# Encoder block on eight cores: normalised input transposed by DMA with the norm weight in the row scaling, gate tiles requested one by one, five gate staging buffers

**Profile.** One profiled execution on the slowest core, in us unless ns is written; L12 is line 12 of the kernel. 1 busy time (PEld: TensorE's weight loads), 2 busy tenths in 40 slices (PEclk: granted clock), 3 DMA queues, 4 the chain that ended last, 5 costly groups with the idle time before them and its releaser, 6 DMA issues.

```text
span 2393.0 us, 55541 instructions; the slowest of 8 cores (2369.0 to 2393.0 us)
## 1 busy us (share of the span) xinstructions
PE 2299.3 (96%) x16750; PEld 1199.4 (50%) x17044; DVE 1091.7 (46%) x2218; ACT 1371.9 (57%) x2421; POOL 498.6 (21%) x710
## 2 busy tenths in 40 slices
PE   5999999999999999999999899999998999999998
PEld 3555444544545555555555455555554555555443
DVE  3434211132544564465445544554555455646542
ACT  2333266765567666766576566766675567675111
POOL 2112011112321321133012301340133012311200
PEclk9999999999999999999999999999999999999999
DMA  9899466668899564366335633563356335535353
GB/s 195 162 189 182 99 215 167 184 170 225 222 200 190 186 220 132 100 199 216 111 109 181 242 108 105 189 235 118 107 184 222 111 113 190 213 112 193 132 190 106
DMA packets 153378, 402.56 MB, mean 168 GB/s; under 512 B 16288, under 2 KB 58528, under 8 KB 151056
## 3 DMA queue, kind: packets, MB, share of 16 engines
q1 hardware_dynamic: 107136, 308.49, 39.4%
q0 software_dynamic: 45968, 90.51, 18.8%
HBM read 362.20 MB, written 88.64 MB: 188 GB/s over the span
## 4 chain that ended last, share of the span: by engine, by line
PE 90%; DMA 4%; issue 2%; DVE 2%; ACT 1%; POOL 0%; SPq 0%; ACTq 0%; DVEq 0%; POOLq 0%
PE psf L1410 25%; PE psf L1306 14%; PE psf L1425 12%; PE psf L1361 8%; PE psf L1271 7%; PE psf L1389 4%; PE psf L1373 4%; PE psf L1198 2%; PE psf L1222 2%; PE psf L1225 2%; PE psf L1210 2%; DMA sgG<-g_scr 2%; PE psf L1319 1%; DMA g_scr<-gst 1%; PE psf L1282 1%
## 5 line engine op out<-in xcount | busy, mean ns | idle before, releaser
L1503 ACT ACTIVATE Pt<-psf,cst 128x512 bf16<-128x512 f32 x1160 | 716.9, 691 | 251.8 <-PE psf L1306 170.5
L1410 PE MATMUL psf<-mT,Wr 128*128 128x512 bf16 x2696 | 639.1, 379 | 12.8 <-issue 4.2
L1410 PEld LDWEIGHTS psf<-mT,Wr 128*128 128x128 bf16 x2816 | 255.6, 98 | 317.5 <-issue 57.6
L1306 PEld LDWEIGHTS psf<-kvv,Pt 128*128 128x128 bf16 x5664 | 351.0, 98 | 122.7 <-issue 55.0
L1306 PE MATMUL psf<-kvv,Pt 128*128 128x129 bf16 x5664 | 409.4, 221 | 2.4 <-DVE acc L1667 1.4
L1506 ACT ACTIVATE Pt<-psf 128x512 bf16<-128x512 f32 x444 | 247.1, 600 | 149.5 <-DVE psf L1635 67.7
L1425 PE MATMUL psf<-Wr,hidT 128*128 128x512 bf16 x1345 | 320.3, 379 | 6.8 <-DVE h L1757 1.7
L1635 DVE SCALAR_TENSOR_TENSOR psf<-wtab,psf 128x512 f32<-128x512 f32 x256 | 163.8, 690 | 170.8 <-PE psf L1271 170.4
L1361 PE MATMUL psf<-Zt,Wg 128*128 128x512 bf16 x988 | 233.4, 383 | 6.0 <-ACT gst L1521 3.8
L1271 PE MATMUL psf<-qn,kvk 64*128 64x512 bf16 x708 | 215.8, 382 | 7.8 <-ACT gst L1521 3.5
L1271 PE MATMUL psf<-qs,kvk 64*128 64x512 bf16 x708 | 215.8, 382 | 7.7 <-DVE sgG L1723 7.6
(11 more groups left out here) (128 smaller groups left out, 2287.5 us busy)
## 6 DMA issues: line engine op xcount, KB each, us to landing
Wr<-w_scr SPq DMA_DIRECT2D x316, 512.0 KB, 4.7
g_scr<-gst SPq DMA_DIRECT2D x128, 256.0 KB, 4.3
sgG<-g_scr SPq DMA_DIRECT2D x56, 512.0 KB, 9.9
w_scr<-w_units POOLq DMA_DIRECT2D x40, 512.0 KB, 17.4
kvv<-v_scr POOLq DMA_DIRECT2D x16, 1032.0 KB, 7.2
xt<-x SPq DMA_DIRECT2D x32, 512.0 KB, 9.9
kvk<-k_scr POOLq DMA_DIRECT2D x32, 512.0 KB, 5.9
h<-x SPq DMA_DIRECT2D x32, 512.0 KB, 7.5
```

The lines of the kernel that those rows point to most:

```text
L1306: ins = pe.matmul(PS3[:, 4 + qb // 2, at:at + 129], lhsT=pt[:, qb * 128:(qb + 1) * 128], rhs=va, start=(x["first"] and qb in (0, 2)), stop ...
L1410: ins = pe.matmul(bank(rbank(name)), lhsT=w[:, c * 256 + f % 2 * 128:c * 256 + (f % 2 + 1) * 128], rhs=mT[:, c, :], start=(c == 0), stop=( ...
L1503: act.activation(out=Pt[u["e"] % NPT][:, :], in_=sbank(u), func=AF.Exp, scale=0.125, bias=cst[:, col:col + 1]).then_inc(a_p, 1)
```

**Old kernel.**

| | us |
|---|---|
| median of 3 runs (2391.01 to 2485.22) | 2396.62 |
| the profiled execution: its time / its span | 2394.58 / 2393.0 |
| TensorE matmuls busy | 2299.3 (96%) |
| ScalarE busy | 1371.9 (57%) |
| VectorE busy | 1091.7 (46%) |
| GpSimd busy | 498.6 (21%) |
| first K projection (L1198) starts at, by the chain of waits | 28.69 |
| TensorE busy in 45 to 95 / 95 to 140 / 140 to 190 / 190 to 240 | 49.66 / 44.68 / 49.68 / 49.68 |
| share of the DMA engines in the same four stretches | 0.84 / 0.88 / 0.87 / 1.08 |
| TensorE busy in 500 to 1000 / 1000 to 1500 / 1500 to 2000 | 486.12 / 481.83 / 482.48 |

**Reference program.**

```python
h = concat([meta (16 rows), x (4096 rows)])                    # D_MODEL = 1024
z = rms_norm(h, norm_mix)                                      # y = h * rsqrt(mean(h*h) + eps) * norm_mix
proj = z @ w_in                                                # q, k, v of branches A and B, two gates
y_a = differential_attention(qa, ka, va, ...)                  # 4 heads, all keys, ALiBi bias
y_b = windowed_gqa(qb, kb, vb, sink)                           # 8 heads, window 128
merged = sigmoid(ga) * (y_a @ w_branch_a) + sigmoid(gb) * (y_b @ w_branch_b)
h = h + merged @ w_out
h = h + swiglu(rms_norm(h, norm_ffn), w_ff_gate, w_ff_up, w_ff_down)
out = rms_norm(h, norm_final)[:, 16:]
```

**Modification.** The norm weight is now loaded spread over all partitions (512 KB, into `gfin`, which later takes the final norm's weight), and the row scaling multiplies by it. The blocks 1 to 32 are written into `Zt` by transposing DMAs that SyncE issues; only the 16 meta rows still go through TensorE. `Y` takes the gate tiles in the order 0, 1, 7, 2, ..., 6. The requests for tiles 2 to 6 follow the last uses inside `dn`, one at a time. There are five `gst` buffers instead of four. The scheduler's estimates follow.

```diff
+GATED = (0, 1, 7, 2, 3, 4, 5, 6)
+NG = 5
-    for f in range(8):
+    for f in GATED:
         for br in range(2):
             yield "Y", T, f, br
@@ scheduler
-                            rd["sg", T + 1, f] = rd["job"] + 3.0 + 3.0 * (f - 1)
+                            rd["sg", T + 1, f] = rd["job"] + 1.0 + 2.5 * (f - 1)
+        elif k == "lx":
+            return ("dn", st[1] - 1, 1, 3, 5) in done
@@ program_tensor
-                pe.wait_ge(v_xs, kb + 1)
-                if kb >= 2:
-                    pe.wait_ge(v_zh, kb - 1)
-                for c in range(8):
-                    ins = pe.transpose(out=pv[:, c, 0:rows], in_=xs[kb % 2][:rows, c * 128:(c + 1) * 128],
-                                       identity=ident[:rows, :rows])
-                ins.then_inc(t_tr, 1)
+                if arg == 0:
+                    ...
             if kind == "K" and i == 0:
-                pe.wait_ge(v_zh, 5 + 4 * t)
+                for n in range(4):
+                    pe.wait_ge(d_zt[n], 16 * (t + 1))
@@ program_vector
-            if kb >= 2:
-                ve.wait_ge(t_tr, kb - 1)
-            ve.tensor_scalar(out=xs[kb % 2][:rows, :], in0=xt[kb % 4][:rows, :], scalar1=stt[:rows, 4 + kb % 4, 0:1],
-                             scalar2=None, op0=ALU.mult).then_inc(v_xs, 1)
+            if kb == 2:
+                ve.wait_ge(t_tr, 1)
+            elif kb > 2:
+                ve.wait_ge(d_zt[(kb - 3) % 4], 16 * ((kb - 3) // 4 + 1))
+            ve.scalar_tensor_tensor(out=xs[kb % 2][:rows, :], in0=xt[kb % 4][:rows, :], scalar=stt[:rows, 4 + kb % 4, 0:1],
+                                    in1=gfin[:rows, :], op0=ALU.mult, op1=ALU.mult).then_inc(v_xs, 1)
...
-                    ve.tensor_tensor(out=Zt[(kb - 1) // 4][:, :, (kb - 1) % 4 * 128:((kb - 1) % 4 + 1) * 128],
-                                     in0=pv[:, :, 0:rows], in1=gmix[:, :].unsqueeze(2).broadcast_to([128, 8, rows]),
-                                     op=ALU.mult).then_inc(v_zh, 1)
@@ program_sync
         load_block(1)
+        sp.dma_start(out=gfin[:], in_=n_mix.partition_broadcast(128)).then_inc(d_mix, 16)
         sp.dma_start(out=ident[:], in_=ident_d).then_inc(d_id, 16)
         load_block(2)
-        sp.dma_start(out=gmix[:], in_=n_mix).then_inc(d_gmix, 16)
         load_block(3)
         load_block(4)
...
             if what == "turn":
+                if arg > 0:
+                    sp.wait_ge(v_xs, arg + 1)
+                    sp.dma_start_transpose(out=Zt[(arg - 1) // 4][:, :, (arg - 1) % 4 * 128:((arg - 1) % 4 + 1) * 128],
+                                           in_=xs[arg % 2][:]).then_inc(d_zt[(arg - 1) % 4], 16)
                 if 5 <= arg + 4 < 33:
                     load_block(arg + 4)
...
-            if k == "dn" and st[2:] == (1, 3, 5) and st[1] < 6:
-                sp.wait_ge(t_job, ring[st[:4]]["j"] + 1)
-                for f in range(2, 7):
-                    load_gates(st[1] + 1, f)
             for u in units_done(st):
+                if st[0] == "dn" and st[4] < 5:
+                    nu += 1
+                    sp.wait_ge(t_u, nu)
+                else:
+                    sp.wait_ge(t_job, ring[ring_job(st)[0]]["j"] + 1)
+                if st[0] == "dn" and st[2:4] == (1, 3) and st[4] < 5 and st[1] < 6:
+                    load_gates(st[1] + 1, 2 + st[4])
                 if unit_at[u] + NW < len(unit_at):
...
                     load_unit(unit_at[u] + NW)
```

More of the change, by code:

```diff
@@ L657, in may @@
                 return False
-            return st[1] == 0 or ("Y", st[1] - 1, 7, 1) in done
+            return st[1] == 0 or ("Y", st[1] - 1, GATED[-1], 1) in done
+        elif k == "lx":
+            return ("dn", st[1] - 1, 1, 3, 5) in done
         elif k == "Y":
@@ L909, in build_nc @@
     w_gates = din("w_gates", [4, 8, 128, 512])
-    n_mix = din("norm_mix", [128, 8])
+    n_mix = din("norm_mix", [D])
     n_ffn = din("norm_ffn", [128, 8])
@@ L941, in build_nc @@
     cst = A.alloc("cst", [128, 288], F32)
-    gmix = A.alloc("gmix", [128, 8], F32)
     gffn = A.alloc("gffn", [128, 8], F32)
@@ L1002, in build_nc @@
     gst_at = G.off
-    gst = [G.alloc("gst", [128, 512], F32) for _ in range(4)]
+    gst = [G.alloc("gst", [128, 512], F32) for _ in range(NG)]
     Z = Arena(nc, gst_at, G.off)
@@ L1047, in sem @@
         return nc.alloc_semaphore(name)
-    d_id, d_gmix, d_slots, d_const, v_lam, a_lam, v_chain, p_ones = sem("d_id"), sem("d_gmix"), sem("d_slots"), sem("d_const"), sem("v_lam"), sem("a_lam"), sem("v_chain"), sem("p_ones")
+    d_id, d_mix, d_fin, d_slots, d_const, v_lam, a_lam, v_chain, p_ones = sem("d_id"), sem("d_mix"), sem("d_fin"), sem("d_slots"), sem("d_const"), sem("v_lam"), sem("a_lam"), sem("v_chain"), sem("p_ones")
     d_xt = [sem(f"d_xt{i}") for i in range(4)]
-    a_sq, p_rs, v_xs, t_tr, v_zh = sem("a_sq"), sem("p_rs"), sem("v_xs"), sem("t_tr"), sem("v_zh")
+    d_zt = [sem(f"d_zt{i}") for i in range(4)]
+    a_sq, p_rs, v_xs, t_tr, v_zm = sem("a_sq"), sem("p_rs"), sem("v_xs"), sem("t_tr"), sem("v_zm")
     p_half, p_chain = sem("p_half"), sem("p_chain")
@@ L1063, in build_nc @@
     a_seed = sem("a_seed")
-    d_gst = [sem(f"d_gst{i}") for i in range(4)]
+    d_gst = [sem(f"d_gst{i}") for i in range(NG)]
     d_w, t_u = [sem(f"d_w{i}") for i in range(NW)], sem("t_u")
@@ L1078, in build_nc @@
     first_seed = [st[1] for st in steps if st[0] == "seed" and st[1]["br"] == "B"][0]
-    NCONST = 9
+    NCONST = 8
     GLAST = ring["G", 7, 7, 1]["j"]
@@ L1145, in units_done @@
     def units_done(st):
-        if st[0] == "Y" and st[2] in (3, 7):
+        if st[0] == "Y" and st[2] in (3, GATED[-1]):
             return [unit(st[1], "Y", st[2], st[3])]
@@ L1162, in program_tensor @@
             if what == "turn":
-                kb = arg
-                rows = block_rows(kb)
-                pv = bankb(6 + kb % 2).rearrange("p (c t) -> p c t", t=128)
-                pe.wait_ge(v_xs, kb + 1)
-                if kb >= 2:
-                    pe.wait_ge(v_zh, kb - 1)
-                for c in range(8):
-                    ins = pe.transpose(out=pv[:, c, 0:rows], in_=xs[kb % 2][:rows, c * 128:(c + 1) * 128],
-                                       identity=ident[:rows, :rows])
-                ins.then_inc(t_tr, 1)
+                if arg == 0:
+                    pv = bankb(6).rearrange("p (c t) -> p c t", t=128)
+                    pe.wait_ge(v_xs, 1)
+                    for c in range(8):
+                        ins = pe.transpose(out=pv[:, c, 0:16], in_=xs[0][:16, c * 128:(c + 1) * 128], identity=ident[:16, :16])
+                    ins.then_inc(t_tr, 1)
                 continue
@@ L1176, in program_tensor @@
             if kind == "K" and i == 0:
-                pe.wait_ge(v_zh, 5 + 4 * t)
+                for n in range(4):
+                    pe.wait_ge(d_zt[n], 16 * (t + 1))
+            if kind == "Km" and i == 0:
+                pe.wait_ge(v_zm, 1)
             if t == 0 and kind not in seen:
@@ L1228, in program_tensor @@
         pe.wait_ge(d_wg, 64)
-        pe.wait_ge(v_zh, 33)
         def bank_free(behind):
@@ L1518, in program_scalar @@
                 g = 2 * q + br
-                if g >= 4:
-                    act.wait_ge(d_gst[g % 4], 16 * (g // 4))
-                act.activation(out=gst[g % 4][:, :], in_=bank(rbank(st[:4])), func=AF.Tanh, scale=0.5).then_inc(a_free, 1)
+                if g >= NG:
+                    act.wait_ge(d_gst[g % NG], 16 * (g // NG))
+                act.activation(out=gst[g % NG][:, :], in_=bank(rbank(st[:4])), func=AF.Tanh, scale=0.5).then_inc(a_free, 1)
             elif k == "sq":
@@ L1559, in norm_in @@
             ve.wait_ge(p_rs, kb + 1)
-            if kb >= 2:
-                ve.wait_ge(t_tr, kb - 1)
-            ve.tensor_scalar(out=xs[kb % 2][:rows, :], in0=xt[kb % 4][:rows, :], scalar1=stt[:rows, 4 + kb % 4, 0:1],
-                             scalar2=None, op0=ALU.mult).then_inc(v_xs, 1)
+            if kb == 2:
[4 more added lines that the diff above has]
+                                    in1=gfin[:rows, :], op0=ALU.mult, op1=ALU.mult).then_inc(v_xs, 1)
+        ve.wait_ge(d_mix, 16)
         norm_in(0)
-        ve.wait_ge(d_gmix, 16)
         ve.wait_ge(p_ones, 4)
@@ L1572, in program_vector @@
                     norm_in(kb + 1)
-                rows = block_rows(kb)
-                pv = bankb(6 + kb % 2).rearrange("p (c t) -> p c t", t=128)
-                ve.wait_ge(t_tr, kb + 1)
                 if kb == 0:
+                    pv = bankb(6).rearrange("p (c t) -> p c t", t=128)
+                    ve.wait_ge(t_tr, 1)
                     for r in range(8):
[L1578 to L1581, removed]
-                    ve.tensor_tensor(out=Zt[(kb - 1) // 4][:, :, (kb - 1) % 4 * 128:((kb - 1) % 4 + 1) * 128],
-                                     in0=pv[:, :, 0:rows], in1=gmix[:, :].unsqueeze(2).broadcast_to([128, 8, rows]),
-                                     op=ALU.mult).then_inc(v_zh, 1)
```

(31 more changed lines are left out.)

**After the run.** New time over old: 1.020, so slower.

The changed kernel took 2442.88 us (median of 4 runs) against 2396.39 us before, a ratio of 1.020 with a 95% interval of 1.0183 to 1.0218, some 46 us slower. The forecast was 2392 us, 2372 to 2430, so the time lies above its range; whether the loss is over 2% the interval leaves open. Some executions run at a lower granted clock on the cores of a die and last longer (2595.31 us in one of the four here); ratios and profiles are of the others, of which the kernels with moved casts and with the opening on TensorE have only one each, so no ratio is given for them.

A forecast was written before the change was run, and what follows sets the result against it. TensorE was taken to set the pace, so only its work or waits could win. Transposes -12.6, gates -9, landings +10 and the opening +7 gave -4.6 us, or 2392 us, range 2372 to 2430.

The forecast's parts named there:

- What is removed: Transposes on TensorE: the 28 turns of eight after the opening, at 0.45 us each, give 12.6 us.
- The gates: In the merge, waits of 15.1 us about halve with earlier requests; the fifth buffer saves one or two: together 9 us.
- The landing of a transposing DMA: First stage, last block of a tile: 8 us to land against 6.9 us, about 1.5 us wait at seven tiles, 10 us.
- two stores, landing after 6.3 and 6.6 us: Smaller transfers from the same queue, cited from the earlier profile before estimating 8 us for a transposing one.
- The opening: Before the first keys: a landing of about 6 us plus 2 us of loads, less some 1.2 us eviction, 7 us more.
- the 2 us that were put down for later loads: In the opening: the 512 KB norm weight load stands ahead of blocks 2 to 4; 2 us of later loads.
- strongest adverse way: First stage: transposing DMAs of 12 us each make 48 us a tile instead of 33, about 2510 us; no own chance.

**Why the prediction was wrong.**

The main cause of the slowdown is that a turned block now arrives by DMA, and these DMAs land 9 to 19 us after they are issued where they run beside GpSimd's casting copies. The DMA engines were 0.84 to 1.08 busy from 45 to 240 us before anything was added. TensorE waited 80.9 us for them ahead of key projections, and the first stage ended 62.6 us later. Two experiments carry this. With the casting copies taken out of the later part of the stage, no key group after 141 us waited any more, and a tile took 31.14 us instead of 32.93 before the change. With the transposing DMAs replaced by plain copies of the same 256-byte pieces (the blocks then stay unturned), the kernel was still 1.7% slower than before. So the loss comes from the place and the pieces, and hardly from the transposing.

Point by point:

- **What is removed.** The forecast took 28 x 0.45 = 12.6 us of transposes off TensorE. That is right: with the casting copies out of the way a tile is 32.93 - 31.14 = 1.8 us shorter, four turns of 0.45.
- **The gates.** The forecast gave 9 us for the earlier requests, the new order and the fifth buffer. The direction was right and the size too small. With the gate part alone the kernel took 2378.24 us, a ratio of 0.9933 (0.9916 to 0.995), and the span behind the first stage was 17 to 19 us shorter. The waits for gates went from 15.1 to 1.2 us, where half had been expected, and TensorE's waits for an eviction of gates from 7.3 us to 3.6. In the changed kernel this part was won in full, and hid 17 us of the first stage's loss.
- **The landing of a transposing DMA: the step that failed.** The forecast called it 8 us, "so about 1.5 us of wait at each of seven tiles, 10 us". The median was even lower, 5.6 us, but it is the late ones that TensorE meets: 11.65, 8.69, 18.01 and 16.15 us on the chain, 39.0 us of wait in four tiles and none in the other three. The estimate was taken from two stores, landing after 6.3 and 6.6 us and called smaller, of which one has 512 KB, twice the size. By their access patterns their pieces are 512 bytes (256 of them) and 4,096 bytes (128 of them), while these DMAs move in 1,024 pieces of 256 bytes. It also took a median where the worst landings count. In 2,048-byte pieces, the same 256 KB requested at the same points (again unturned) brought the kernel's ratio from 1.020 down to 1.006, and the late waits from 39.0 us to 23.2.
- **The opening.** The forecast had 7 us and the trace has 25.0: two landings in series took 15.5 and 19.1 us beside the weight casts, where one of 6 us was assumed. With 2,048-byte copies they took 6.8 and 7.4 us. With the four opening blocks left to TensorE, keys started at 27.5 us with the spread norm weight still loaded first, so the 2 us that were put down for later loads did not show. Yet the kernel gained only about 10 us, as the next DMAs met the same weight casts and 7 us were lost again behind the first stage.
- **The clock, a term that the sum lacked.** After each of the four later waits, the next 32 matmuls took 9.2 to 9.9 us instead of 6.91, at a granted clock of 0.71 to 0.77 on average, between the levels of 1.2 and 2.4 GHz. Together 10.1 us. The first key group took 1.1 us longer than before too, but at a granted clock of 1.00.
- **The other side.** The forecast's strongest adverse way, DMA engines that are held much longer than by a copy, was near in kind but wrong in its reason: 12 us for every landing and 2510 us. Here the median landing was 5.6 us and only some were late. A loss over 2% got a chance of 0.14; it came to 2.0%, 1.8 to 2.2% by the interval.

So the first stage, forecast at -12.6 + 10 + 7 = +4 us, came to +62.6, and the part behind it, forecast at -9, to -16.9. The second miss hid some of the first.

The Trainium skill, in "DMA: Bandwidth & Descriptors", section "Queues, rings and completion order", says that each DMA engine takes turns between the rings it has work for, a packet at a time. The runs agree in direction: beside the casts the same bytes landed sooner in fewer pieces (6.8 and 7.4 us against 16.3 and 17.0 in the opening). That the small pieces are late because of these turns is an inference; no run here isolates it. The Trainium skill's page "DMA: Bandwidth & Descriptors", section "Latency and other measured facts", gives 261 GB/s as the effective bandwidth of a transposing DMA whose middle dimension is not contiguous; an estimate by that figure is 1.0 us for 256 KB. Here the shortest landing was 3.2 us and the median 5.6, so the bandwidth alone does not tell when such a DMA lands.

What stays open: how much of the 23 us that remained with 2,048-byte copies is bandwidth and how much the order inside the queue. With the last turn of each tile placed ahead of the queries the stage's end stayed within 3 us. That does not decide it: SyncE, held for up to 9.6 us by one transposing DMA, issued one of the late requests 1.8 us later than before and the other three only 2.0 to 4.0 us earlier, and TensorE waited 12.4 us for ScalarE's evictions instead. How much of the late landings is this hold on SyncE, and how much the transfer, is open too; the plain copies, held for 0.6 us at the median, were late as well.

**What to carry to other kernels.**

Moving work from TensorE to the DMA engines pays only where these have room at that very moment. Read their share and the other queue's copies in the stretch, before pricing a landing by its median. Count the pieces as well as the bytes, and look at the worst landings among those that the busy engine will wait for. When one part of a change wins (here 17 us on the gates) and another loses (63 us), run each alone; the winning part by itself was the better kernel.

**What the runs showed of the hardware.**

- A transposing DMA of 128 x 1024 bf16 moves as 1,040 packets under 512 bytes: 49,952 in the changed kernel against 16,672 with copies in 2,048-byte pieces in its place, 33,280 for 32 of them. Plain copies in 256-byte pieces made 1,024 each (49,440 in all). It lands like a plain copy in 256-byte pieces: 3.2/5.6/19.6 us against 3.0/6.2/19.3.
- Issuing one held SyncE for 1.2 us at the least, 1.5 us at the median and up to 8.5 us; loads and stores behind it in SyncE's order then started late. The plain copy of the same pieces held it for 0.6 us at the median, but there the issue of the block load behind it took long instead, up to 11.5 us.
- A short standstill was enough for a lower clock. The last query groups of the second tile ended at 114.77 + 6.91 = 121.7 us, the keys started at 127.92, 6.2 us later, and that key group took 9.89 us instead of 6.91 at a granted clock of 0.71; single matmuls in such groups took up to 634 ns instead of 379.
- Casting copies slow other users too: with eleven of them moved behind the first stage, gate stores landed after a median of 6.6 us and up to 18.8, against a median of 3.8 us in the changed kernel.
